# A hybrid decoder step: the samples' queries spread as two stacked fp32r parts, and the order of w_out_ssm blocks and scores

### Which function is being tuned?

```python
proj = u @ w_in
z, xbc, dt_raw, q, k, v, gate_a, gate_b = jnp.split(proj, cuts, axis=-1)
...
branch_a = group_rms_norm(y, ssm_norm_g).astype(u.dtype) @ w_out_ssm
...
# prompt: per head, masked windows of keys
s = jnp.einsum('bnidhe,bnjdhe->bndhij', qb, kb, preferred_element_type=f32)
...
# sample: one new query against the selected cached keys
s = jnp.einsum('bthe,btihe->bthi', q * (ATTN_HEAD_DIM ** -0.5), kv_sel[:, :, :, 0], preferred_element_type=f32)
...
merged = jax.nn.sigmoid(gate_a) * branch_a + jax.nn.sigmoid(gate_b) * branch_b
return merged @ w_out, new_conv, h_new, new_kv
```

### What was edited?

The samples' query rows are split in two fp32r parts, `qhi` (ScalarE's copy from PSUM, rounded on writing) and `qlo` (VectorE: the PSUM value less `qhi`). They lie in partitions 64 to 71 and 96 to 103 of a tile that GpSimd clears first, and one fp32r product with `own_rows2`, which has a one in both rows of a sample, adds them in PSUM. On TensorE, one block of `from_ssm` now stands before each of the pairs 2 to 9, and the last pair follows after the fourth pair. VectorE forms `qlo` ahead of head 6 and does the first gate product ahead of head 9, in place of after all heads.

```diff
+        own_rows2 = place(SM + 880, "own_rows2", [P, TS], F32R)
...
+        qsplit = place(SA + 4224, "qsplit", [P, 768], F32R)
...
+            pool.wait_ge(S("ysq_sum"), GROUPS)
+            g.memset(qsplit[BLK:P, :].bitcast(F32), 0.0).then_inc(S("rel_ready"), 1)
...
+            act.wait_ge(S("rel_ready"), 5)
+            a.activation(qsplit[BLK:BLK + TS, :], psum[0:TS, 0:2, :].rearrange("p b c -> p (b c)")[:, 0:768],
+                         ACT.Copy).then_inc(stage("qhi_done"), 1)
...
+            own.then(v.tensor_tensor(own_rows2[BLK:BLK + QW + TS, :], ident[BLK:BLK + QW + TS, BLK:BLK + TS],
+                                     ident[BLK:BLK + QW + TS, BLK + QW:BLK + QW + TS], ALU.add))
...
             for h in range(NH):
+                if h == 6:
+                    dve.wait_ge(*reached("qhi_done"))
+                    v.tensor_tensor(qsplit[BLK + QW:BLK + QW + TS, :],
+                                    psum[0:TS, 0:2, :].rearrange("p b c -> p (b c)")[:, 0:768],
+                                    qsplit[BLK:BLK + TS, :].bitcast(F32), ALU.subtract).then_inc(stage("qlo_ready"), 1)
+                if h == 9:
+                    gated_a(0)
...
-            gated_a(0)
             for b in range(TS // 2):
                 query_times_keys(b)
...
                 if b == 0:
                     pe.wait_ge(S("qkvs_ready"), 2)
+                    pe.wait_ge(*reached("qlo_ready"))
...
-                one = bc(ident[0:TS, b:b + 1], [TS, P])
-                q = qkvs[:, 0:6, :].rearrange("b f c -> b (f c)")
+                rows_ = slice(BLK, BLK + QW + TS)
+                one = bc(own_rows2[rows_, b:b + 1], [QW + TS, P])
+                q = qsplit[rows_, :]
...
             sample_turns()
-            scores(2)
-            scores(3)
             for n in range(4):
-                scores(4 + 2 * n)
-                scores(5 + 2 * n)
                 from_ssm(n)
+                scores(2 + 2 * n)
+                scores(3 + 2 * n)
+            scores(10)
+            scores(11)
             query_spread(0)
             query_spread(1)
```

More of the change, by code:

```diff
@@ L104, in build @@
         STAGES = {
-            "act_stage": ("aln_done", "aw_done", "sexp_done", "sln_done", "sw_done", "gexp_done", "gmT_ready",
+            "act_stage": ("qhi_done", "aln_done", "aw_done", "sexp_done", "sln_done", "sw_done", "gexp_done", "gmT_ready",
                           "eye_ready", "yswap_ready"),
             "pool_stage": ("ones_ready", "zero_ready", "ident_ready", "pj_clear"),
-            "dve_stage": ("dt_abs", "acum_ready", "ys_done", "rstd_ready", "norm_done", "adiff_ready", "coef_ready",
+            "dve_stage": ("dt_abs", "acum_ready", "ys_done", "rstd_ready", "norm_done", "qlo_ready", "adiff_ready", "coef_ready",
                           "sarg_ready", "ssum_ready", "sdiff_ready", "sp_ready", "selfo_ready", "gdiff_ready",
@@ L1326, in _, with gated_a @@
             last.then_inc(stage("norm_done"), 1)
-            for h in range(NH):
+            def gated_a(pair):
+                dve.wait_ge(S("native_used"), 2 * pair + 2)
+                if pair == 0:
+                    dve.wait_ge(S("bank_free"), NT)
+                ga = gates[:, 2 * pair:2 * pair + 2, :]
+                v.tensor_tensor(ga, psum[:, 6:8, 0:T], ga, ALU.mult).then_inc(S("a_read"), 1)
+            for h in range(NH):
+                if h == 6:
[5 more added lines that the diff above has]
+                    gated_a(0)
                 bs = bias[:, h % 2, :]
@@ L1363, in ast_of @@
                 return ast[:, k, :, :] if gi is None else ast[:, k, :, gi * HG:(gi + 1) * HG]
[L1365 to L1371, removed]
             keys = [min(P, PAST // d) for _, d in DIL]
```

### What did one profiled run look like?

How to read it: one execution, slowest core, us unless ns; L and a number is a source line. 1 busy time by engine, 2 the same in 40 slices (tenths; PEclk the granted TensorE clock), 3 DMA queues, 4 the chain that set the end, 5 groups by cost and what they waited for, 6 DMA issues and landing times.

```text
span 1413.8 us, 24522 instructions
## 1 busy us (share of the span) xinstructions
PE 1335.3 (94%) x10146; PEld 657.0 (46%) x10146; DVE 564.8 (40%) x887; ACT 281.5 (20%) x592; POOL 92.9 (7%) x203
## 2 busy tenths in 40 slices
PE   6999999999999899999999999999999999999996
PEld 5998788977774333333333322333333322233322
DVE  2986899987344432221322122212132212222123
ACT  4767554552210100000000000000000000000002
POOL 1000001302200000000000000000000000000000
PEclk9999999999999899999999999999999999999999
DMA  8798998999967799999999999999999999999993
GB/s 231 273 375 283 325 336 296 325 383 357 401 253 315 299 407 405 428 428 429 427 427 429 429 428 427 429 428 426 427 429 430 426 428 429 429 427 428 430 428 157
DMA packets 106115, 539.74 MB, mean 382 GB/s; under 512 B 11108, under 2 KB 74196, under 8 KB 78468
## 3 DMA queue, kind: packets, MB, share of 16 engines
q1 hardware_dynamic: 95152, 523.82, 91.6%
q10 hardware_dynamic: 9652, 10.92, 2.6%
q0 software_dynamic: 1264, 4.35, 0.8%
HBM read 522.69 MB, written 60.56 MB: 413 GB/s over the span
## 4 chain that ended last, share of the span: by engine, by line
PE 53%; DMA 38%; DVE 5%; ACT 1%; issue 1%; POOL 1%; SPq 0%; ACTq 0%; DVEq 0%
DMA wmh<-in_w_down_dram 36%; PE psum L2221 12%; PE psum L2240 11%; PE psum L1974 4%; PE psum L1753 3%; PE psum L1755 3%; PE psum L1754 3%; PE psum L2207 3%; PE psum L1747 2%; PE psum L2140 2%; PE psum L2257 2%; DMA x_scratch<-xbc 1%; PE psum L2261 1%; DVE wlow L1105 1%; PE psum L2015 1%
## 5 line engine op out<-in xcount | busy, mean ns | idle before, releaser
L2221 PE MATMUL psum<-wnat,xst 128*32 128x512 f32 x1920 | 211.5, 592 | 0.0
L1640 DVE STREAM_TRANSPOSE hturn<-psum 128x1024 f32<-128x1024 f32 x32 | 40.0, 1250 | 399.8 <-PE psum L2221 399.8
L1753 PE MATMUL psum<-xh,wh 128*128 128x264 f32 x464 | 138.5, 298 | 3.5 <-DVE wlow L1105 3.3
L2240 PE MATMUL psum<-wmh,hst 128*64 128x512 f32 x512 | 116.4, 596 | 24.9 <-DMA wmh<-in_w_down_dram 24.0
L1755 PE MATMUL psum<-xh,wlow 128*128 128x264 f32 x464 | 132.7, 286 | 0.0
L1754 PE MATMUL psum<-xl,wh 128*128 128x264 f32 x464 | 132.5, 285 | 0.0
L2221 PEld LDWEIGHTS psum<-wnat,xst 128*32 128x32 f32 x1920 | 62.3, 110 | 143.2 <-issue 137.8
L2240 PE MATMUL psum<-whm,hst 128*64 128x512 f32 x496 | 113.3, 598 | 13.1 <-DMA whm<-in_w_down_dram 13.1
L1046 ACT ACTIVATE sg<-hb 128x512 f32<-128x512 f32 x32 | 20.2, 630 | 528.8 <-DVE hb L1649 528.8
L2221 PE MATMUL psum<-wmh,xst 128*32 128x512 f32 x1024 | 116.5, 595 | 0.8 <-DVE xst L1605 0.8
L2221 PE MATMUL psum<-wmx,xst 128*32 128x512 f32 x992 | 112.1, 592 | 0.0
(11 more groups left out here) (421 smaller groups left out, 1543.8 us busy)
## 6 DMA issues: line engine op xcount, KB each, us to landing
wnat<-in_w_gate_up_dram SPq DMA_DIRECT2D x62, 2048.0 KB, 23.5
wmh<-in_w_gate_up_dram SPq DMA_DIRECT2D x32, 2048.0 KB, 20.5
wmh<-in_w_down_dram SPq DMA_DIRECT2D x32, 2048.0 KB, 25.5
wmx<-in_w_gate_up_dram SPq DMA_DIRECT2D x31, 2048.0 KB, 22.0
whm<-in_w_down_dram SPq DMA_DIRECT2D x31, 2048.0 KB, 25.5
wraw<-in_w_in_dram SPq DMA_DIRECT2D x37, 1024.0 KB, 9.1
out_dram<-in_cache_kv_w_dram SPq DMA_DIRECT2D x32, 1023.5 KB, 10.6
hs<-in_state_ssm_dram SPq DMA_DIRECT2D x8, 1024.0 KB, 10.5
```

Source lines behind the costliest of these rows:

```text
L1640: v.transpose(hturn[:, :].rearrange("p (f c i) -> p f c i", c=4, i=QW), psum[:, at:at + 2, :].rearrange("p h (f i c) -> p (h f) c i", c=4, ...
L1753: mm(out, hi[:, k, :], xh[:, k, :], start=(k == 0), stop=False)
L2221: last = mm(bank[at + h][q * QW:(q + 1) * QW, :], x_rows[:, h, k, :], w[:, q, :, :, :], start=(k == 0), stop=(k == KT - 1))
L2240: last = mm(bank[2][BLK * half:BLK * half + BLK, :], hst[:, k, :, :].rearrange("p h r -> p (h r)"), w[:, col:col + 512], start=(k == 0), s ...
```

### How long did it take before?

| | us |
|---|---|
| median of three runs | 1417.13 |
| the profiled execution | 1415.51 |
| its span in the trace | 1413.8 |
| TensorE (PE) busy | 1335.3 (94%) |
| VectorE (DVE) busy | 564.8 (40%) |
| ScalarE (ACT) busy | 281.5 (20%) |
| share of the chain that ended last: PE | 53% |
| the same: DMA, nearly all of it `w_down` landing | 38% |

### What was expected?

TensorE set the pace from 304 to 361 us; alone it would end some 13 us earlier, but VectorE becomes the limit, leaving 9 us that pass to the end: 1408.5 us, range 1404 to 1414.5.

### What happened to the run time?

Run time went down by 0.53%.

The change took the kernel to 1408.72 us, median of seven runs, against 1415.03 us before: ratio 0.9947, 95% interval 0.9925 to 0.9969. Measured again later beside other kernels, it was 1408.36 us against 1419.19, ratio 0.9927 (0.9911 to 0.9943). The kernel before was timed anew beside each set of kernels (1415.03, 1417.89 and 1419.19 us), so a kernel is compared with the time before of its own set. The profiled execution took 1408.72 us, with a span of 1407.0.

A forecast was written before the change was run, and what follows sets the result against it.

The forecast's parts named there:

- The spread: TensorE's query spreads, 304 to 361 us: 768 fp32r columns take 0.35 us instead of 1.29, eight queries giving back 7.5 us.
- The order: TensorE, 304 to 361 us: a block ahead of each score pair removes waits and slow block (2.0 + 2.3 us), slow scores (1).
- VectorE as the limit: Same stretch: VectorE's idle 7.4 us nearly vanishes, it becomes the limit, and TensorE waits 1 to 2 us at a time.
- The sum: Attention weights' turns at about 352 instead of 361 us: 9 us, from some 13 on TensorE less VectorE's part.
- To the end: After the stretch: weights' queue waits 45.9 us for TensorE, so the gain passes on and experts' stream starts equally earlier.
- The other side: New VectorE waits drop the clock over several blocks, 2.3 us each; cache copies hold up DMA; 1420 us. Over 0.3% slower: 0.04.

### Why was the prediction right in its time, and wrong about the order?

The main cause of the gain is the cheaper spread of the queries. With the fp32r spread alone, in the old order, the kernel took 1403.78 us against 1417.89 before, and 1407.07 against 1419.19 when measured again. With the new order alone it took 1417.93 against 1417.89, no change that can be measured. The whole change took 1408.72 against 1415.03, and 1408.36 against 1419.19.

**The spread: right in kind and in size.** The prediction put an fp32r spread of 768 columns at 0.35 us in place of 1.29, 7.5 us for eight samples. In the traces two spreads take 0.89 us where two took 2.77, so 0.44 in place of 1.39 with the change of weights, each 0.1 dearer than forecast and the difference the same. The four pairs together fall from 11.32 to 3.98 us in the run with the spread alone, 7.34 us less; the 3.98 hold 0.4 us in which the last pair waited for VectorE. A second, identical spread behind the first started 0.35 us after it. The Trainium skill, in "FP8 and Floating Point Precision", section "TensorE Precision Notes", states that true FP32 goes through the array in four passes. The trace before agrees: 512 columns took 0.86 us, and four passes of 512 columns at 2.4 GHz make an estimated 0.85 at one column a clock, the pace that 264 fp32r columns in 0.12 us suggest.

**The order: this step failed.** The prediction had the new order take away TensorE's two waits of about 1 us, the slow first block (6.09 us for 3.76) and some slow scores, 5 us in all. The first block did come out at 3.76 us. But the waits moved: TensorE now waits 0.71 and 1.61 us at the last two heads, 2.3 us in place of 2.0. In all five traces with this order (the whole change twice, the order alone, the two with doubled work) the granted clock fell behind those waits, and the next block took 5.2 to 6.7 us. With the order alone, where the chain runs through TensorE, that slow work takes back most of what the early waits had cost: the stretch from the first score to the first turn of the weights is 55.2 us in place of 56.5, 1.3 less where 5 were forecast.

In the whole change the slow block is not on the chain, and the order costs time on VectorE. A block ahead of the second pair of scores leaves VectorE idle for 3.22 us at its third head, and its waits for scores come to 7.5 us, where with the old order and the same fp32r spread they come to 4.0. So its heads end later, and its first product with a query starts 30.05 us after the first score, where in the old order it starts after 26.61. The stretch is 47.6 us with the new order and 44.7 us without it, in two traces each.

**VectorE as the limit: right, but for another reason than its work alone.** The prediction had VectorE take back 4 us of a 13 us gain on TensorE. Its waits for the queries did vanish (7.4 us to 0.0), and from 327 us on the chain runs through it. With one of its products made twice (5.4 us more work, 4.3 of it before the last spread) the stretch was 7.2 us longer; the rest came from a slow block behind a new wait of TensorE. With the spread made twice the stretch was 2.7 us longer, of which 1.2 to 1.5 us are a block at a lower clock, so TensorE is close behind. Most of VectorE's share of the loss is the 3.22 us that it now waits, which the sum of the prediction did not have.

**The sum: right by luck, from a step that failed.** Forecast were 9 us in this stretch; measured were 8.94 (56.54 to 47.60). Yet 5 us of the forecast were put down to the order, and in the whole change the order brought none of them. Against the trace before, the spread alone takes off 11.8 us: 7.34 in the spreads, 1.40 in a block between them that was slow in the trace before (5.23 us for 3.83), 0.73 up to the first block, and 2.33 from there to the first spread, which is what the first block was too slow by. The new order gives 2.8 to 2.9 of that back.

The 11.8 less the 7.34 are the clock. Timeline of TensorE before:

```profile
310.02 0.49 PE L1957 MATMUL psum<-qkv 64*128 64x128 f32 x2 [0.98 <-DVE pa L1332]
...
311.93 0.79 PE L1957 MATMUL psum<-qkv 64*128 64x128 f32 x2 [0.98 <-DVE pa L1332]
...
313.50 6.16 PE L1974 MATMUL psum<-zz,wnat 128*128 128x264 f32 x16
...
349.52 5.23 PE L1974 MATMUL psum<-zz,wnat 128*128 128x264 f32 x16
```

And with the spread alone, second trace:

```profile
308.98 0.48 PE L1971 MATMUL psum<-qkv 64*128 64x128 f32 x2 [0.98 <-DVE pa L1354]
...
310.88 0.48 PE L1971 MATMUL psum<-qkv 64*128 64x128 f32 x2 [0.98 <-DVE pa L1354]
...
311.73 3.83 PE L1988 MATMUL psum<-zz,wnat 128*128 128x264 f32 x16
```

In the only trace of the old order with fp32 spreads the clock fell behind two early waits of 0.98 us (3.1 us) and once more between the spreads, with no wait ahead (1.4 us). In both traces with the fp32r spread and the old order it held, behind the very same two waits. The spread comes after the early waits, so it can't be the direct cause there, and why the clock held stays open.

Those two traces are also of the fastest executions of the spread alone (1402.63 us of five, 1402.75 of six), with a mean granted clock of 0.992 over the run where its others had 0.984 to 0.990. So the 2.8 us that the order costs are shown for these traces and not for the typical execution, and whether dropping the order would make the kernel faster stays open. One comparison puts the median of the spread alone 1.3 us below the whole change, inside the interval; the profiled executions put their spans 3.9 us apart (1401.0 and 1404.9).

**To the end: right, less one microsecond.** The first turn of the weights stands 8.08 us earlier than before and the first router product 8.06, so nothing in between gave way, as the 45.9 us that the weights' queue waited for TensorE before had suggested. The third gather of expert rows stands 7.33 us earlier and the end 6.8. The first of these losses lies at the first gather, where TensorE's 48 products took 5.35 us and had taken 4.39. The forecast of 1408.5 us started from 1417.13, the median of three runs; on seven runs the kernel before took 1415.03, so by the medians the gain was 6.3 us where 8.6 were forecast, and 10.8 when measured again.

**The other side** did not come. The time from the first turn to the first router product stayed at 52.4 us, so the cache copies held nothing up there. The clock did fall behind the new waits, over one block and not several, while VectorE set the pace.

### What carries over to other kernels?

An fp32 product that only copies rows (a product by ones) can be had from two stacked fp32r parts at about a third of the time: here 7.3 us less on TensorE, in a stretch where VectorE waited 7.4 us for it, and with that change alone a kernel 12 to 14 us shorter by its medians. Before moving a long block ahead of short products, look at who consumes the short ones: here the waits saved on one engine, 2 us, came back on the same engine later, and 3.2 us more on the other. When a change has two parts, time each alone; the sum of this one was right and its split was not.

### What was not expected of the hardware?

The same two waits of 0.98 us at the same place of TensorE's program let the granted clock fall in one trace (mean 0.63 over the next 6.5 us, a block of 6.09 us) and left it at 1.00 in two others. The waits of 0.7 and 1.6 us were followed by a fall in five traces out of five. In the run with VectorE's product made twice, a wait of 1.96 us was followed by a block of 3.83 us and so by no fall, and one of 2.07 us by a block of 6.37.
